# Square sums of q and k in two fp32r matmuls instead of one fp32 matmul, and an earlier weight split in the last chunk

## The chip, the cores and the metric

The kernel runs on one core of a Trainium2 chip. The metric is device time in microseconds of that core, the median of the runs of a kernel. The engines are TensorE (PE in the profile, its weight loads PEld), VectorE (DVE), ScalarE (ACT), GpSimd (POOL) and SyncE (SP), whose queue issues all DMAs here. Each engine works through its own list of instructions in order; they meet at semaphores.

## What is computed

One layer of a hybrid streaming encoder over a prompt of 2048 tokens and a sample of 64, in fp32, with a model width of 1024. A projection feeds three branches (GLA linear attention, a pooling mixer, gated DeltaNet), whose outputs are gated, merged and projected again. The change touches the DeltaNet input path:

```python
qkv, conv_buf_new = short_conv(gdn_qkv, conv_buf, gdn_conv)   # 4 taps, then SiLU; 1536 channels
cq, ck, cv = jnp.split(qkv, (GDN_KW, 2 * GDN_KW), axis=-1)     # 512 channels each, 4 heads of 128
q = l2norm(to_heads(cq, GDN_HEADS)) * (GDN_DK ** -0.5)         # l2norm: a * rsqrt(sum(a*a, -1) + EPS)
k = l2norm(to_heads(ck, GDN_HEADS))
v = to_heads(cv, GDN_HEADS)
```

and, at the end of the recurrence, the place where the branch projection `o @ wo` gets its first weights and its first inputs.

## The kernel before

The kernel has three phases. The project phase multiplies the normed input (tokens along the free axis, 2112 of them) with blocks of 128 columns of the projection weights. Operands of these products are kept as a high part, rounded to fp32r, and a low part, the difference: a product is three fp32r matmuls (high by high, high by low, low by high). A block is five token tiles (`PROJ_TILES`) of 416, 416, 448, 416 and 416 columns, each of 8 x 3 matmuls into one of two PSUM banks (`dense`); ScalarE or VectorE takes a tile out while TensorE fills the other bank (`act_free`, `dve_free`). GpSimd splits the weights of block f into `w_hi` and `w_lo` when block f-2 is finished (`weights.split`, L188 and L190).

Twelve of the blocks, numbers 0 to 11 of the convolution stage, are the channels of q, k and v: 0 to 3 are q, 4 to 7 are k, 8 to 11 are v, a head each. A **slot** is the time of one block on TensorE (`conv_project`). The order of work around it is written out by hand for each engine, and spans three slots:

- In slot b TensorE makes the tiles of block b (L393 to L395), and ScalarE copies each to a row `X` (`conv_block`, L659 to L664).
- When all five tiles of block b are copied, at the start of slot b+1, VectorE runs `conv(b)`: three copies of three elements for the cache (L938, L941), then four taps (L954, L956) into `Y`. Behind it in VectorE's queue come `conv_norm(b-1)` (L970, the row of block b-1 times its reciprocal norm) and `conv_silu(b)` (L965).
- In slot b+1, after its tile 2, ScalarE writes the sigmoid of `Y` to the row `T` (`conv_sigmoid`, L670), VectorE multiplies it in (`conv_silu`), and after tile 3 ScalarE writes the squares of the result to `T` (`squares`, L674).
- In slot b+2 TensorE sums the squares over the 128 channels by a matmul with a matrix of ones (`square_sums`, L494): the sums of tiles 0 and 1 ahead of tile 0 of the block, 2 and 3 ahead of tile 1, 4 ahead of tile 2. They alternate between two banks of `side`. ScalarE takes each sum out with a logarithm (`norm_logs`, L678, into `T`), and after the fifth makes the reciprocal root (`norm_exp`, L685 or L688). It then serves `conv_norm`.

Only blocks 0 to 7 (q and k) have squares, so sums stand in slots 2 to 9. `T` serves in turn for the sigmoid, the squares, the logs and the reciprocal norm.

The second phase, `chunk_phase`, runs the two recurrences in chunks of 128 tokens, and between their steps the late gate products (`gate_products`, six groups a chunk, each announced by `gate_ready`). In its last chunk, when TensorE has no gate product left, SyncE loads the first branch weights (`wo_ring`), the first branch outputs (`o_raw`) and the second weights (`load_in_chunk_phase`) into the room of the gate products' input. At the end of the chunk, behind `head_norm` and `gate_outputs`, `early_split.high` on ScalarE and `early_split.low` on VectorE split them into high and low parts, before the closing phase starts behind a barrier of all engines. The third phase, `closing_phase`, makes the branch projections (L2593 to L2595), the merge and the output projection.

Of the kernel before, what the change touches and what calls it, by code (L numbers as in the profile page):

```python
# [10 lines left out]
P = 128  # L11
# [118 lines left out]
class ChunkInputs:  # L130
# [5 lines left out]
    def __init__(self, nc, context, held):  # L136
        words = 2 * self.ROWS * P + 2 * HEADS * P
        self.bytes = context.enter_context(nc.sbuf_tensor("rows_then_inputs", [P, words], F32))
# [126 lines left out]
def project_phase(nc, d, hi, lo, consts, weights, first):  # L265


    with ExitStack() as ctx, Held(nc) as held:
# [11 lines left out]
        sig = first.at(rows[2], rows[3]).rearrange("p (s t) -> p s t", s=2)  # L280
        pool_w = first.at(rows[3], rows[4]).rearrange("p (g m) -> p g m", g=4)
        Y = sb("row_y", [P, 2, ROW])

# [61 lines left out]
        conv_silu_ready = sem("conv_silu_ready")  # L345
        squares_ready = sem("squares_ready")
        norm_ready = sem("norm_ready")
        qkv_ready = sem("qkv_ready")
# [8 lines left out]
        with nc.Block() as block:  # L357
            @block.gpsimd
            def _(pool):
# [8 lines left out]
                with pool.Fori(2, F_LATE // 2) as i:  # L368
                    for p in range(2):

                        pool.wait_ge(dense_ready, i * (2 * PROJ_TILES) + (p - 1) * PROJ_TILES)
                        weights.split(nc, pool, i, i * 2 + p, p)
                pool.wait_ge(dense_ready, (F_LATE - 2) * PROJ_TILES)
# [3 lines left out]
            def _(pe):  # L377
# [103 lines left out]
                def square_sums(j, odd):  # L481

                    def two(tile):

                        if tile == 0:
                            pe.wait_ge(squares_ready, j + 1)
                        if tile > 2:
                            return
                        for t in range(2 * tile, min(2 * tile + 2, PROJ_TILES)):
                            if isinstance(j, int) and j == 0 and t < 2:  # L490
                                pe.wait_ge(side_free, 6 * PROJ_TILES + t - 1)
                            else:
                                pe.wait_ge(norm_free, j * PROJ_TILES + (t - 1))
                            nc.tensor.matmul(side[:, (t + odd) % 2, 0:width(t)], ones, T[:, span(t)],  # L494
                                             start=True, stop=True).then_inc(side_ready, 1)
                    return two
# [33 lines left out]
            def _(act):  # L530
# [141 lines left out]
                def squares(j, p):  # L672
                    act.wait_ge(conv_silu_ready, j + 1)
                    nc.scalar.activation(T[:, 0:NT], Y[:, p, 0:NT], ACT.Square).then_inc(squares_ready, 1)  # L674

                def norm_logs(j, t, odd):
                    act.wait_ge(side_ready, j * PROJ_TILES + (6 * PROJ_TILES + t + 1))
# [13 lines left out]
                def conv_slot(j, p, normed=None, square=True):  # L691
# [6 lines left out]
                    for t in range(PROJ_TILES):  # L698
                        if normed is not None:
                            for u in range(2 * t, min(2 * t + 2, PROJ_TILES)):  # L700
                                norm_logs(j - 2, u, 1 - p)
                        if normed is not None and 2 * t + 1 == PROJ_TILES:
                            norm_exp(j - 2, normed)
# [6 lines left out]
                        if t == 3 and square:  # L710
                            squares(j - 1, 1 - p)

                act.wait_ge(halo_set, 1)

                act.wait_ge(side_free, 6 * PROJ_TILES)
                conv_slot(0, 1, square=False)
                conv_slot(1, 0)
# [38 lines left out]
            def _(dve):  # L756
# [174 lines left out]
                def conv(j, p, stored=None):  # L931
# [18 lines left out]
                    for i in range(4):  # L950
# [9 lines left out]
                        else:  # L960
                            ins.then_inc(conv_ready, 1)

                def conv_silu(j, p, last=False):
                    dve.wait_ge(conv_sig_ready, j + 1)
                    ins = nc.vector.tensor_tensor(Y[:, p, 0:NT], Y[:, p, 0:NT], T[:, 0:NT], ALU.mult)  # L965
                    ins.then_inc(qkv_ready if last else conv_silu_ready, 1)

                def conv_norm(j, p):
# [156 lines left out]
def chunk_phase(nc, d, consts, h_hi, h_lo, late, early_split, weights, first):  # L1125
# [17 lines left out]
    with ExitStack() as ctx, Held(nc) as held:  # L1143
# [134 lines left out]
        with nc.Block() as block:  # L1278
            @block.sync
            def _(sp):  # L1280
# [22 lines left out]

                def gate_traffic(c, half, next_half, swap=False):

# [4 lines left out]
                    for T in range(TILES):  # L1310
# [4 lines left out]
                        if swap and r == 1:  # L1315

                            sp.wait_ge(gate_ready, c * TILES + (T + 1))
                            load_h(t)
                        sp.wait_ge(gate_taken, c * TILES + (T + 3))
                        sp.dma_start(gates[:, bass.ds(c * 2 + (EARLY_GATES - 2 + r - half * LATE_GATES), 1),  # L1320
# [61 lines left out]
                store(CHUNKS - 1, CHUNKS - 2)  # L1382
                gate_traffic(CHUNKS, 1, None)


                sp.wait_ge(out_stored, 16 * 5)
                sp.wait_ge(outg_stored, 16 * 5)
                for q in range(2):
                    sp.wait_ge(gate_stored[q], 16 * ((CHUNKS // 2 + 1) * TILES // 2 + 1))
                late.load_in_chunk_phase(sp, d)  # L1390
                store_states(CHUNKS, "new_gdn_prompt", "new_gla_prompt")
# [254 lines left out]
            def _(act):  # L1646
# [49 lines left out]
                def chunk(this, then):  # L1696
# [148 lines left out]
            def _(dve):  # L1845
# [55 lines left out]
                def chunk(this, then):  # L1901
# [220 lines left out]
class EarlySplit:  # L2122
# [7 lines left out]
    def __init__(self, nc, held, weights_at, slot_at):  # L2130
# [12 lines left out]
        self.o_high, self.o_split = (held.add(nc.alloc_semaphore(n)) for n in ("o_high", "o_split"))  # L2143

    def high(self, act, nc, late):
        act.wait_ge(late.o_landed, 16)
        nc.scalar.copy(self.o_hi[0][:, :, :], late.o_raw[:, 0:4]).then_inc(self.o_high, 1)
        act.wait_ge(late.wo_landed[0], 16)
        nc.scalar.copy(self.wo_hi[:, :, :], late.wo_ring[:, 0]).then_inc(self.wo_high, 1)
        nc.scalar.copy(self.o_hi[1][:, :, :], late.o_raw[:, 4:8]).then_inc(self.o_high, 1)  # L2150

    def low(self, dve, nc, late):
        def difference(lo, raw, hi):
            return nc.vector.tensor_tensor(lo[:, :, :], raw, hi[:, :, :].bitcast(F32), ALU.subtract)
        dve.wait_ge(self.o_high, 1)
        difference(self.o_lo[0], late.o_raw[:, 0:4], self.o_hi[0]).then_inc(self.o_split, 1)
        dve.wait_ge(self.wo_high, 1)
        difference(self.wo_lo, late.wo_ring[:, 0], self.wo_hi).then_inc(self.wo_split, 1)

# [884 lines left out]
```

## Time and profile before

| | |
|---|---|
| median of 3 runs | 2467.62 us (2466.26 to 2468.43) |
| the profiled execution, device time | 2469.36 us |
| its span, first to last instruction | 2467.6 us |
| mean granted TensorE clock, share of full speed | 0.991 |
| TensorE busy | 2403.4 us, 97% of the span |
| VectorE, ScalarE, GpSimd busy | 1191.9, 714.0, 897.3 us (48%, 29%, 36%) |

Matmuls are pipelined, so a busy TensorE is one that has some matmul under way, and a matmul's duration is longer than the step from one start to the next. The step is what a matmul costs in a row of them. The granted clock is the TensorE clock that the chip let it have, as a share of full speed (1.00 is 2.4 GHz, 0.50 is 1.2 GHz). A share of busy time over the whole span says nothing of one stage; the stages here differ.

### The profile page before, as it was taken

How to read it: one execution, taken by the hardware profiler on the slowest of the kernel's cores; microseconds unless marked ns; L12 is line 12 of the kernel's file. 1: busy time of each engine (PE TensorE's matmuls, PEld its weight loads, DVE VectorE, ACT ScalarE, POOL GpSimd, SP SyncE). 2: the span in 40 equal slices, each digit the busy share in tenths (PEclk: the TensorE clock that was granted, in tenths of full speed). 3: DMA queues.
4: the chain of work that ended last, by engine and by line, in shares of the span. 5: the costliest groups of instructions: out<-in, count | busy, mean ns of one | idle time of the engine just before them, and what ended most of it. 6: DMA issues, size and time to landing. Idle time of an engine off the chain costs nothing. (4 is left out here: it accounts for less than half of the span.)

```text
span 2467.6 us, 37963 instructions
## 1 busy us (share of the span) xinstructions
PE 2403.4 (97%) x14719; PEld 2246.3 (91%) x14719; DVE 1191.9 (48%) x1955; ACT 714.0 (29%) x1439; POOL 897.3 (36%) x792
## 2 busy tenths in 40 slices
PE   7999999999999999999999999999999989999997
PEld 6989999999999999997999999899999989999786
DVE  5720111222466665005666666566666553325886
ACT  6311111111145441113233322333323242223433
POOL 1212112111112112215555665556655433334554
PEclk9999999999999999999999999999999999999999
DMA  5213422100111122141432234632343075554443
GB/s 169 76 70 113 193 78 78 44 35 35 70 45 60 52 91 86 56 139 51 132 91 86 80 107 127 221 86 80 94 122 100 33 265 210 191 174 145 136 160 116
DMA packets 192579, 265.00 MB, mean 107 GB/s; under 512 B 15072, under 2 KB 167920, under 8 KB 186992
## 3 DMA queue, kind: packets, MB, share of 16 engines
q1 hardware_dynamic: 192496, 263.86, 33.0%
q8 instruction: 57, 0.93, 0.2%
q14 instruction: 26, 0.21, 0.0%
HBM read 164.54 MB, written 99.29 MB: 107 GB/s over the span
## 5 line engine op out<-in xcount | busy, mean ns | idle before, releaser
L393 PE MATMUL dense<-h,w_hi 128*128 128x416 f32 (+1 forms) x1640 | 590.6, 360 | 0.0
L394 PE MATMUL dense<-h,w_hi 128*128 128x416 f32 (+1 forms) x1640 | 582.5, 355 | 0.0
L395 PE MATMUL dense<-h,w_lo 128*128 128x416 f32 (+1 forms) x1640 | 581.8, 355 | 0.0
L188 POOL TENSOR_TENSOR w_hi<-w_raw,zero 128x1024 fp32r<-128x1024 f32 x77 | 149.0, 1935 | 1091.5 <-PE dense L395 795.4
L1444 PE MATMUL gate_bank<-h,w_hi 128*128 128x352 f32 x1632 | 422.3, 340 | 0.0
L393 PEld LDWEIGHTS dense<-h,w_hi 128*128 128x128 f32 x1640 | 310.3, 189 | 13.4 <-issue 6.2
L394 PEld LDWEIGHTS dense<-h,w_hi 128*128 128x128 f32 x1640 | 308.9, 188 | 11.3 <-issue 4.5
L395 PEld LDWEIGHTS dense<-h,w_lo 128*128 128x128 f32 x1640 | 309.3, 189 | 7.1
L1444 PEld LDWEIGHTS gate_bank<-h,w_hi 128*128 128x128 f32 x1632 | 272.7, 189 | 8.8 <-issue 0.7
L1444 PE MATMUL gate_bank<-h,w_lo 128*128 128x352 f32 x816 | 263.7, 323 | 0.0
L2593 PE MATMUL y<-o_hi,wo_hi 128*128 128x352 f32 x576 | 187.9, 326 | 7.3 <-PEq L107 6.6
L190 POOL TENSOR_TENSOR w_lo<-w_raw,w_hi 128x1024 fp32r<-128x1024 f32 x77 | 188.1, 2442 | 6.0
L2595 PE MATMUL y<-o_hi,wo_lo 128*128 128x352 f32 x576 | 186.6, 324 | 0.0
L2594 PE MATMUL y<-o_lo,wo_hi 128*128 128x352 f32 x576 | 186.5, 324 | 0.0
L1822 POOL TENSOR_TENSOR gla_att<-gla_att,masked 128x256 f32<-128x256 f32 (+1 forms) x118 | 103.4, 877 | 159.1 <-DVE masked L1962 151.2
L1444 PEld LDWEIGHTS gate_bank<-h,w_lo 128*128 128x128 f32 x816 | 153.8, 188 | 0.0
L1710 ACT COPY X<-x_bank 64x256 f32<-64x256 f32 x164 | 60.2, 367 | 277.0 <-PE x_bank L1508 276.1
L2678 DVE TENSOR_TENSOR prod<-y,gate 128x1056 f32<-128x1056 f32 x48 | 60.3, 1256 | 140.7 <-PE y L2595 139.1
L2873 POOL TENSOR_TENSOR part<-prod 128x352 f32<-128x352 f32 x48 | 59.1, 1231 | 173.5 <-DVE prod L2678 173.5
L842 DVE SCALAR_TENSOR_TENSOR row_y<-dense,rows_then_inputs 128x416 f32<-128x416 f32 (+1 forms) x40 | 26.3, 658 | 198.3 <-ACT rows_then_inputs L627 198.3
L2593 PEld LDWEIGHTS y<-o_hi,wo_hi 128*128 128x128 f32 x576 | 108.9, 189 | 9.0 <-issue 6.8
L2594 PEld LDWEIGHTS y<-o_lo,wo_hi 128*128 128x128 f32 x576 | 108.9, 189 | 0.0
(266 smaller groups left out, 4104.1 us busy)
## 6 DMA issues: line engine op xcount, KB each, us to landing
w_raw<-in_w_in SPq DMA_DIRECT2D x77, 512.0 KB, 5.9
rows_then_inputs<-scratch_feat SPq DMA_DIRECT2D x16, 1856.0 KB, 9.4
scratch_feat<-row_y SPq DMA_DIRECT2D x28, 1056.0 KB, 4.9
gate<-scratch_gates SPq DMA_DIRECT2D x11, 2112.0 KB, 8.7
scratch_gates<-gate_row SPq DMA_DIRECT2D x102, 176.0 KB, 1.8
o_raw<-scratch_branch_out SPq DMA_DIRECT2D x6, 2112.0 KB, 13.1
scratch_h_second<-h SPq DMA_DIRECT2D x2, 4224.0 KB, 19.4
h<-scratch_h_second SPq DMA_DIRECT2D x6, 1408.0 KB, 7.7
```

The lines of the kernel that those rows point to most:

```text
L188: nc.gpsimd.tensor_tensor(self.hi[:, p], raw, zeros, ALU.add).then_inc(self.high_ready, 1)
L190: nc.gpsimd.tensor_tensor(self.lo[:, p], raw, self.hi[:, p].bitcast(F32), ALU.subtract).then_inc(self.split_ready, 1)
L393: nc.tensor.matmul(out, w_hi[:, p, k], hi.tile(k, t), start=(k == 0), stop=False)
L394: nc.tensor.matmul(out, w_hi[:, p, k], lo.tile(k, t), start=False, stop=False)
L395: mm = nc.tensor.matmul(out, w_lo[:, p, k], hi.tile(k, t), start=False, stop=(k == KD - 1))
L1444: mm = matmul(gate_bank[:, T % 2, 0:TW], w[:, slot(r), k], h[:, k, t * TW:(t + 1) * TW], start=(k == 0 and part == 0), stop=(k == KD - 1 a ...
L1710: last = copy(X[a:a + HALF], x_bank[a:a + HALF, :, a:a + HALF])
L1822: ins = tt(own, own, halves_packed(masked[0:n, :, l, 0:n // 2], s), ALU.add)
L2593: nc.tensor.matmul(out, wo_hi[m][:, k], h, start=(k == 4 * b), stop=False)
L2594: nc.tensor.matmul(out, wo_hi[m][:, k], l, start=False, stop=False)
L2595: mm = nc.tensor.matmul(out, wo_lo[m][:, k], h, start=False, stop=(k == 4 * b + 3))
L2678: nc.vector.tensor_tensor(prod[:, m % 2], y[:, m % 2, :, 0:BT], g, ALU.mult).then_inc(y_gated, 1)
```

## The change

Each square sum, one fp32 matmul of the ones by the squares, becomes two fp32r matmuls that add into the same bank: the ones by the high part of the squares, and the ones by the low part. The ones are copied once to an fp32r tile. ScalarE makes the high parts (`square_high`, a copy into one of two slots, `sq_hi`), VectorE the low parts (`square_low`, squares less high part, written in the place of the squares in `T`). ScalarE makes highs 0 and 1 right behind the squares, highs 2 and 3 behind the logs 0 and 1 of the next slot, and high 4 behind the logs 2 and 3. VectorE has the five lows in `conv_silu`, behind the product. TensorE waits for each low by itself (`sq_split`), no longer for the squares at once.

In the last chunk, SyncE issues the late loads when TensorE's last gate product is ready, ahead of its wait for ScalarE's copy of the last gates, and without its wait for gate stores. ScalarE casts the first branch weights ahead of the two head norms, VectorE subtracts ahead of the two output scalings; in `high` and `low` they fall away, and what is left there are the branch outputs. (`split_blocks`, also in the diff, wraps the same loop in a function.)

```diff
 def project_phase(nc, d, hi, lo, consts, weights, first):
...
+        SQ_SLOTS = 2
...
+        sq_hi = rounded_at("sq_hi", first.bytes_at + 4 * rows[2], SQ_SLOTS * SIG_W) \
+            .rearrange("p (s t) -> p s t", s=SQ_SLOTS)
+        sq_lo = rounded_at("sq_lo", first.bytes_at + 4 * rows[1], NT)
+        ones_r = rounded_at("ones_r", first.bytes_at + 4 * rows[3], P)
...
                     def two(tile):
-                        if tile == 0:
-                            pe.wait_ge(squares_ready, j + 1)
...
                         for t in range(2 * tile, min(2 * tile + 2, PROJ_TILES)):
...
-                            nc.tensor.matmul(side[:, (t + odd) % 2, 0:width(t)], ones, T[:, span(t)],
-                                             start=True, stop=True).then_inc(side_ready, 1)
+                            pe.wait_ge(sq_split, j * PROJ_TILES + t + 1)
+                            nc.tensor.matmul(side[:, (t + odd) % 2, 0:width(t)], ones_r[:, :],
+                                             sq_hi[:, t % SQ_SLOTS, 0:width(t)], start=True, stop=False)
+                            nc.tensor.matmul(side[:, (t + odd) % 2, 0:width(t)], ones_r[:, :], sq_lo[:, span(t)],
+                                             start=False, stop=True).then_inc(side_ready, 1)
...
+                def square_high(j, t):
+                    act.wait_ge(squares_ready, j + 1)
+                    last = max(u for u in range(PROJ_TILES) if u % SQ_SLOTS == t % SQ_SLOTS)
+                    before = (j - 1) * PROJ_TILES + last if t < SQ_SLOTS else j * PROJ_TILES + (t - SQ_SLOTS)
+                    if not isinstance(j, int) or before >= 0:
+                        act.wait_ge(side_ready, before + 6 * PROJ_TILES + 1)
+                    nc.scalar.copy(sq_hi[:, t % SQ_SLOTS, 0:width(t)],
+                                   T[:, span(t)]).then_inc(sq_high, 1)
...
                             for u in range(2 * t, min(2 * t + 2, PROJ_TILES)):
                                 norm_logs(j - 2, u, 1 - p)
+                            for u in range(2 * t + 2, min(2 * t + 4, PROJ_TILES)):
+                                square_high(j - 2, u)
...
                         if t == 3 and square:
                             squares(j - 1, 1 - p)
+                            for u in range(SQ_SLOTS):
+                                square_high(j - 1, u)
...
+                def square_low(j, t):
+                    dve.wait_ge(sq_high, j * PROJ_TILES + t + 1)
+                    nc.vector.tensor_tensor(sq_lo[:, span(t)], T[:, span(t)],
+                                            sq_hi[:, t % SQ_SLOTS, 0:width(t)].bitcast(F32), ALU.subtract).then_inc(sq_split, 1)
...
                 def conv_silu(j, p, last=False):
...
                     ins.then_inc(qkv_ready if last else conv_silu_ready, 1)
+                    if not last:
+                        for t in range(PROJ_TILES):
+                            square_low(j, t)
...
 def chunk_phase(nc, d, consts, h_hi, h_lo, late, early_split, weights, first):
+                        if then is not None and T == TILES - 1:
+                            then()
...
-                gate_traffic(CHUNKS, 1, None)
-                sp.wait_ge(out_stored, 16 * 5)
-                sp.wait_ge(outg_stored, 16 * 5)
-                for q in range(2):
-                    sp.wait_ge(gate_stored[q], 16 * ((CHUNKS // 2 + 1) * TILES // 2 + 1))
-                late.load_in_chunk_phase(sp, d)
+                def load_late():
+                    sp.wait_ge(gate_ready, (CHUNKS + 1) * TILES)
+                    sp.wait_ge(out_stored, 16 * 5)
+                    sp.wait_ge(outg_stored, 16 * 5)
+                    late.load_in_chunk_phase(sp, d)
+                gate_traffic(CHUNKS, 1, None, then=load_late)
...
+                    if then is None:
+                        early_split.high_weights(act, nc, late)
...
+                    if then is None:
+                        early_split.low_weights(dve, nc, late)
```

## Rows read from the trace of the kernel before

**Rows 1.** By source line, L494: duration in ns; below, idle us and times.

```profile
L494 PE MATMUL side<-rows_then_inputs,constants x80: 510/512/539, 691.4 to 889.4; 128*128 128x416 f32 x64, 128*128 128x448 f32 x16
...
  issue: 5.5, 32
```

**Rows 2.** Timeline of TensorE, one convolution slot: start us, us, instruction [idle before].

```profile
744.50 1.56 PE L494 MATMUL side<-rows_then_inputs,constants 128*128 128x416 f32 x4
...
746.09 0.35 PE L394 MATMUL dense<-h,w_hi 128*128 128x416 f32 x1
746.28 0.35 PE L395 MATMUL dense<-h,w_lo 128*128 128x416 f32 x1
...
771.03 0.51 PE L494 MATMUL side<-rows_then_inputs,constants 128*128 128x416 f32 x1
```

**Rows 3.** Timeline of ScalarE, the same slot.

```profile
741.91 1.97 ACT L674 ACTIVATE rows_then_inputs<-row_y 128x2112 f32<-128x2112 f32 x1 [1.21 <-DVE row_y L965]
...
750.63 0.51 ACT L659 COPY rows_then_inputs<-dense 128x416 f32<-128x416 f32 x1 [2.95 <-PE dense L395]
751.39 1.31 ACT L678 ACTIVATE rows_then_inputs<-side,rows_then_inputs 128x448 f32<-128x448 f32 x2 [0.24 <-PE side L494]
...
764.05 1.97 ACT L670 ACTIVATE rows_then_inputs<-row_y 128x2112 f32<-128x2112 f32 x1
```

**Rows 4.** Timeline of VectorE, the same slot.

```profile
745.42 1.33 DVE L938 COPY rows_then_inputs<-rows_then_inputs 128x3 f32 x1 [3.54 <-ACT rows_then_inputs L664]
746.89 2.42 DVE L941 COPY conv_out<-rows_then_inputs 128x3 f32 x2
749.22 1.44 DVE L954 TENSOR_SCALAR row_y<-rows_then_inputs 128x2048 f32<-128x2048 f32 x2
750.80 7.93 DVE L956 SCALAR_TENSOR_TENSOR row_y<-rows_then_inputs,row_y 128x2048 f32<-128x2048 f32 x6
760.06 2.36 DVE L970 TENSOR_TENSOR row_y<-row_y,rows_then_inputs 128x2112 f32<-128x2112 f32 x1 [1.33 <-ACT rows_then_inputs L685]
766.05 2.36 DVE L965 TENSOR_TENSOR row_y<-row_y,rows_then_inputs 128x2112 f32<-128x2112 f32 x1 [3.63 <-ACT rows_then_inputs L670]
```

**Rows 5.** By source line, closing stage's fp32r casts and subtractions: ns min/median/max.

```profile
L2453 ACT CAST a_hi<-m_raw x32: 602/620/624, 2287.6 to 2437.8; 128x512 fp32r<-128x512 f32 x32
...
L2701 DVE TENSOR_TENSOR a_lo<-m_raw,a_hi x32: 677/680/2592, 2290.6 to 2440.5; 128x512 fp32r<-128x512 f32 x32
```

**Rows 6.** Timeline of GpSimd, the same slot.

```profile
744.84 1.89 POOL L188 TENSOR_TENSOR w_hi<-w_raw,zero 128x1024 fp32r<-128x1024 f32 x1 [22.25 <-PE dense L395]
746.81 2.41 POOL L190 TENSOR_TENSOR w_lo<-w_raw,w_hi 128x1024 fp32r<-128x1024 f32 x1
```

**Rows 7.** By source line, L941: the convolution's two cache copies.

```profile
L941 DVE COPY conv_out<-rows_then_inputs x24: 154/1258/2383, 670.6 to 952.1; 128x3 f32<-128x3 f32 x12, 128x3 f32 x12
```

**Rows 8.** Timeline of the closing stage, GpSimd and VectorE.

```profile
2320.78 2.41 POOL L2869 TENSOR_TENSOR x_again<-normed,x_again 128x1024 f32<-128x1024 f32 x1 [6.40 <-DVE normed L2745]
...
2321.16 2.59 DVE L2701 TENSOR_TENSOR a_lo<-m_raw,a_hi 128x512 fp32r<-128x512 f32 x1
```

**Rows 9.** Windows: us, busy of each engine (instructions), PEclk, DMA share, GB/s.

```profile
1111.00:1114.00 3.00, 0.00 (x0) 0.00 (x0) 0.79 (x4) 1.35 (x2) 0.00 (x0) 1.00 0.16 60
...
1999.00:2003.00 4.00, 3.83 (x13) 3.86 (x14) 3.97 (x3) 2.74 (x2) 0.00 (x0) 0.50 0.76 235
2004.00:2010.00 6.00, 6.00 (x40) 6.00 (x39) 2.61 (x2) 5.21 (x4) 0.00 (x0) 1.00 1.02 365
```

**Rows 10.** Timeline of TensorE, start of the closing phase.

```profile
1999.17 0.63 PE L2593 MATMUL y<-o_hi,wo_hi 128*128 128x352 f32 x1 [6.59 <-PEq L107]
```

**Rows 11.** Timeline of all engines, end of the last chunk.

```profile
1979.24 0.32 PE L1444 MATMUL gate_bank<-h,w_lo 128*128 128x352 f32 x1
...
1982.56 0.34 SPq L2094 DMA_DIRECT2D wo_ring<-in_wo  x1
...
1995.99 1.75 DVE L2154 TENSOR_TENSOR wo_lo<-wo_ring,wo_hi 128x1536 fp32r<-128x1536 f32 x1
```

More of the change, by code:

```diff
@@ L137, in __init__ @@
         words = 2 * self.ROWS * P + 2 * HEADS * P
+        self.bytes_at = (nc.sbuf_base + 31) // 32 * 32
         self.bytes = context.enter_context(nc.sbuf_tensor("rows_then_inputs", [P, words], F32))
@@ L281, in project_phase, with rounded_at @@
         pool_w = first.at(rows[3], rows[4]).rearrange("p (g m) -> p g m", g=4)
+        SQ_SLOTS = 2
+        assert rows[3] + P <= rows[4]
+        def rounded_at(name, offset, words):
+            pad = offset % 32 // 4
+            tile = nc.alloc_sbuf_tensor_at(name, [P, pad + words], F32R, offset=offset - 4 * pad)
+            return tile[:, pad:pad + words]
+        sq_hi = rounded_at("sq_hi", first.bytes_at + 4 * rows[2], SQ_SLOTS * SIG_W) \
+            .rearrange("p (s t) -> p s t", s=SQ_SLOTS)
+        sq_lo = rounded_at("sq_lo", first.bytes_at + 4 * rows[1], NT)
+        ones_r = rounded_at("ones_r", first.bytes_at + 4 * rows[3], P)
         Y = sb("row_y", [P, 2, ROW])
@@ L346, in project_phase @@
         squares_ready = sem("squares_ready")
+        sq_high, sq_split = sem("sq_high"), sem("sq_split")
         norm_ready = sem("norm_ready")
@@ L367, in _, with split_blocks @@
                     weights.split(nc, pool, 1, 2 + p, p)
[L368 to L372, printed above, removed]
+                def split_blocks(first_pair, last_pair):
+                    with pool.Fori(first_pair, last_pair) as i:
+                        for p in range(2):
+                            pool.wait_ge(dense_ready, i * (2 * PROJ_TILES) + (p - 1) * PROJ_TILES)
+                            weights.split(nc, pool, i, i * 2 + p, p)
+                split_blocks(2, F_LATE // 2)
                 pool.wait_ge(dense_ready, (F_LATE - 2) * PROJ_TILES)
@@ L711, in conv_slot @@
                             squares(j - 1, 1 - p)
+                            for u in range(SQ_SLOTS):
+                                square_high(j - 1, u)
                 act.wait_ge(halo_set, 1)
                 act.wait_ge(side_free, 6 * PROJ_TILES)
+                nc.scalar.copy(ones_r[:, :], ones)
                 conv_slot(0, 1, square=False)
@@ L1302, in good, with gate_traffic @@
                     sp.sem_inc(h_good[t], CHUNKS // 2)
-                def gate_traffic(c, half, next_half, swap=False):
+                def gate_traffic(c, half, next_half, swap=False, then=None):
                     if next_half is not None:
@@ L2143, in __init__, with high_weights @@
         self.o_high, self.o_split = (held.add(nc.alloc_semaphore(n)) for n in ("o_high", "o_split"))
+    def high_weights(self, act, nc, late):
+        act.wait_ge(late.wo_landed[0], 16)
+        nc.scalar.copy(self.wo_hi[:, :, :], late.wo_ring[:, 0]).then_inc(self.wo_high, 1)
     def high(self, act, nc, late):
@@ L2147, in high, with low_weights @@
         nc.scalar.copy(self.o_hi[0][:, :, :], late.o_raw[:, 0:4]).then_inc(self.o_high, 1)
-        act.wait_ge(late.wo_landed[0], 16)
-        nc.scalar.copy(self.wo_hi[:, :, :], late.wo_ring[:, 0]).then_inc(self.wo_high, 1)
         nc.scalar.copy(self.o_hi[1][:, :, :], late.o_raw[:, 4:8]).then_inc(self.o_high, 1)
+    def low_weights(self, dve, nc, late):
+        dve.wait_ge(self.wo_high, 1)
+        nc.vector.tensor_tensor(self.wo_lo[:, :, :], late.wo_ring[:, 0], self.wo_hi[:, :, :].bitcast(F32),
+                                ALU.subtract).then_inc(self.wo_split, 1)
     def low(self, dve, nc, late):
-        def difference(lo, raw, hi):
-            return nc.vector.tensor_tensor(lo[:, :, :], raw, hi[:, :, :].bitcast(F32), ALU.subtract)
         dve.wait_ge(self.o_high, 1)
-        difference(self.o_lo[0], late.o_raw[:, 0:4], self.o_hi[0]).then_inc(self.o_split, 1)
-        dve.wait_ge(self.wo_high, 1)
-        difference(self.wo_lo, late.wo_ring[:, 0], self.wo_hi).then_inc(self.wo_split, 1)
+        nc.vector.tensor_tensor(self.o_lo[0][:, :, :], late.o_raw[:, 0:4], self.o_hi[0][:, :, :].bitcast(F32),
+                                ALU.subtract).then_inc(self.o_split, 1)
 PRODUCTS = 7
```

## The prediction

> **What bounds the kernel now.** I read the page first, for the share of each engine, then the timeline of each engine over one convolution slot. TensorE is the bound almost everywhere, and in the convolution stage it waits for nobody: its 80 records of square sums (eight rows of q and k, five sums each, two records to a sum) stood idle only for "issue", 5.5 us over 32 of them [rows 1]. So what TensorE does there counts in full, as long as its inputs come in time.
>
> One slot lasts from the first square sum of a block to the first of the next, 744.50 to 771.03, 26.53 us [rows 2]. Two fp32 sums cost 1.40: from 744.50 to the second matmul of the block at 746.09, less one normal step of 0.19 [rows 2]. Five cost about 3.55, the middle one being 448 wide; the block itself keeps 22.97.
>
> Behind TensorE runs a chain nearly as long. VectorE starts the convolution of the block just finished at 745.42 and ends its taps at 758.73; then come the norm at 760.06, ScalarE's sigmoid at 764.05, VectorE's product at 766.05, and in the same place a slot earlier ScalarE's squares, 741.91 to 743.88 [rows 3, 4]. Squares end 0.62 before TensorE wants them. That small slack is what the reader is to keep: anything over it becomes idle time of TensorE.
>
> **The sums, part by part.** A sum becomes two fp32r matmuls. The nearest row is the fp32r step of the projection, 0.19 for 416 columns [rows 2], so 0.38 a sum (about 0.41 for 448), 1.95 a slot against 3.55: 1.60 saved in each of eight slots, 13 us in all, if nothing makes TensorE wait. The floor of that price is nothing saved (a sum stays at 0.70), the ceiling is this.
>
> The high parts are five ScalarE copies of 416 elements. The nearest row is a cast of 512 at 620 ns [rows 5]; I take 0.53, at most 0.62. The low parts are five VectorE subtractions; a subtraction of 512 into fp32r takes 677 to 680 ns undisturbed and up to 2592 [rows 5]; I take 0.52, at most 0.68 undisturbed.
>
> **Where they stand in the queues.** This decides the case. VectorE gets all five lows in its queue behind the product of block j and ahead of the convolution of block j+1. Highs 2 and 3 come only in the next slot, behind the logs of sums 0 and 1, since they reuse the two slots of the high parts; high 4 comes behind the logs of sums 2 and 3. Sum 2 stands behind tile 0 of the next block in TensorE's queue. So low 4, and with it the convolution, cannot start before TensorE has done a whole tile of the next block. What is queued behind low 4 is conv, norm, product; squares, highs 0 and 1 wait for these, and TensorE's next slot for lows 0 and 1.
>
> I follow it from S, when TensorE starts sum 0. Low 1 is 0.55 behind low 0, so tile 0 starts at S+0.95 and ends at S+5.5 (24 steps of 0.19). Sum 2 gives its result at S+6.1. ScalarE copies tile 0 first (0.51), does logs 2 and 3 (1.31 for the pair [rows 3]) until 7.55, high 4 until 8.1; low 4 ends at S+8.65. Now the convolution starts 8.65 into the slot; before it was 0.92 (745.42 less 744.50).
>
> The convolution gets shorter where it is moved to. Its first three instructions copy 3 elements each and take 1.33 and 2.42 us [rows 4]. They end when GpSimd's two weight-split instructions end: 744.84 plus 1.89 is 746.73, 746.81 plus 2.41 is 749.22 [rows 4, 6]; the third copy, undisturbed, takes 0.154 [rows 7]. Later in the slot GpSimd is idle, so I price the copies at 0.5 together and the rest at 749.22 to 758.73, 9.51: 10.0, with 13.3 (as now) as the other end. Then S+18.7; norm 2.36, S+21.1; sigmoid 1.97, S+23.1; product 2.36, S+25.5; squares 1.97, S+27.5; high 0, S+28.1; each with some 0.05 of signalling.
>
> Low 0 is ready to start at S+28.1, but meanwhile GpSimd has started. TensorE ends its block at S+0.95+22.97+0.79+0.38 = S+25.1, GpSimd follows 0.25 later, splits until S+29.75. What a subtraction of two SBUF operands does beside it is seen in the last stage: one started at 2321.16 while GpSimd ran 2320.78 to 2323.19, and took 2.59, ending 0.56 after it [rows 8]. So low 0 ends at S+30.2 and the next S is at S+30.25. The same would come out with low 0 let in between the two GpSimd instructions, since then low 1 is the one held. The Trainium skill ("SBUF — State Buffer", section "SBUF: two separate sides") says that VectorE with two SBUF inputs and GpSimd take one port pair as an exclusive lock, the loser blocked for the whole instruction; it is the rule that speaks against putting these subtractions there, and by it the slot is this one, while without a lock it would be the 28.65 of the chain. The trace has it as the rule does.
>
> **The clock.** In each slot TensorE now stands idle from S+25.1 to S+30.25, 5.1 us. A gap of that length is not in the trace. After 6.59 idle the granted clock was 0.50 from 1999 to 2003 and 1.00 from 2004 [rows 9, 10], so half speed lasted 3.8 to 4.8 us after work resumed; with a stop of 3.0 and a little more it stayed 1.00 [rows 9]. 5.1 is nearer to 6.59. The half-speed stretch costs half of itself, 1.9 to 2.4; I take 2.1, all of it ahead of low 4 and of the block's end, so it lengthens the slot to 32.35. The Trainium skill ("TensorE: Matmul & The Clock Gate", "Part 1: The HAM clock gate") calls the throttled clock the default, released by activity; by it too the clock would fall here.
>
> **The last chunk.** The loads for the closing phase no longer wait for ScalarE's last gate copy but for TensorE's last gate product, which ends at 1979.56; they went out at 1982.56 [rows 11]: 3.0 earlier. The weight subtraction (1.75 at 1995.99, the last of VectorE in the phase [rows 11]) moves into idle time of VectorE ahead of the output scaling. TensorE resumes at 1999.17 [rows 10]. The gain is at most 3.0, at least nothing (the cast now stands ahead of the head norms and may delay them); I take 1.2, most of the 1.75, because the stores of the last outputs end near there.
>
> **The sum.** Seven slots pass between the first square sum and that of the eighth block. The first start is not late (squares ready well ahead, clock full): 30.25. The other six: 32.35 each. Together 224.35 against 7 x 26.53 = 185.71: +38.6. The eighth slot has no wait behind it: 0.95+22.97+0.79+0.38+2.1 = 27.2 against 26.53, +0.7. Later blocks have no squares and their slack recovers. Less 1.2: +38.1. On the profiled execution's own 2469.4 (its span is 2467.6) that gives 2507.5; the median of the runs stands 1.7 lower, so 2505.7.
>
> **Rivals.**
> *The clock stays full* through 5.1 us of idling: seven slots of 30.25, the eighth 25.1: +26.0-1.4-1.2 = +23.4, 2491. For it: the shorter stop in [rows 9].
> *GpSimd does not hold the lows*, or they slip past it: 28.65 for the first slot, 30.75 for six: +27.4+0.7-1.2 = +26.9, 2494.5. Against it: the 2.59 in [rows 8].
> *The moved convolution stays as long as now* (13.3) and the two lows on the chain take a doubled price: 32.9 and six of 35.0; then the eighth block's sigmoid holds ScalarE's copy of tile 3 and the next block waits 2.2 more: +57.2+2.9-1.2 = +58.9, 2526.5. Against it: the 0.154 in [rows 7].
> *Faster:* the convolution is not held, because low 4 is done within 0.92 of the slot's start plus the chain's slack (1.3 of VectorE's wait ahead of the norm, 0.6 at the squares), so some 2.8; then only TensorE counts: -13-1.2 = -14, 2453. Against it: sum 2 is queued behind 4.55 us of tile 0. It would need sums whose lows do not stand in front of the convolution.
>
> **Chances.** Forecast 0.48; full clock 0.18; no hold 0.12; long convolution 0.15; faster 0.04; the rest, other mixtures, 0.03. The first three alone lie in 2487 to 2512; I reach to 2525, to take in most of the fourth, which leaves about 0.15 out. A change under 0.2% could not be told from none here. Faster 0.04, same 0.03, slower 0.93.
>
> **What would show it.** Right: VectorE idle some 6 us in each of slots 3 to 9 ahead of the low 4 and the convolution's start at about S+8.7 (S+10.8 at half clock); the three small copies short; the subtraction of tile 0 ending just after GpSimd's split; TensorE idle about 5 us at each of seven block ends, granted clock 0.50 after it; slots of 30 to 32.5. The two fp32r matmuls of a sum 0.19 apart. Wrong: slots near 25, TensorE never idle at the block's end, or a convolution that starts at the slot's start as now. A slot of 33 or more would say that a price on the chain is too low.

## The result, and the profile after

The changed kernel takes 2508.58 us (median of four runs, 2505.85 to 2520.86) against 2468.02 (2466.26 to 2469.63): 1.0169 times as long by the estimate over all runs, 95% interval 1.0156 to 1.0182 (the medians alone give 1.0164). The forecast was 2505.7. The profiled execution is the shortest of the four, 2505.85, with a span of 2504.1, 36.5 above that of before.

Mean clock of the core, and the whole-span row of TensorE's granted clock in 40 slices:

```profile
core 0: 2504.1 us, clock 0.984
```

```profile
PEclk9999999999999889999999999999999999999999
```

The clock was 0.991 before. The two slices marked 8 lie at 814 to 939 us, in the convolution stage, and the difference is read there. Timeline of TensorE, one slot (start, us, instruction, idle before), to set beside [rows 2]:

```profile
783.79 0.72 PE L512 MATMUL side<-sq_hi,ones_r 128*128 128x416 f32 x1 [4.90 <-DVE sq_lo L1001]
784.31 0.55 PE L514 MATMUL side<-sq_lo,ones_r 128*128 128x416 f32 x1
...
790.04 0.35 PE L414 MATMUL dense<-h,w_lo 128*128 128x416 f32 x1
...
791.93 0.36 PE L512 MATMUL side<-sq_hi,ones_r 128*128 128x448 f32 x1
...
797.22 0.35 PE L512 MATMUL side<-sq_hi,ones_r 128*128 128x416 f32 x1
...
811.32 0.35 PE L414 MATMUL dense<-h,w_lo 128*128 128x416 f32 x1
816.66 0.71 PE L512 MATMUL side<-sq_hi,ones_r 128*128 128x416 f32 x1 [4.99 <-DVE sq_lo L1001]
```

A sum is now two matmuls, and in a row of full speed they are one normal step each (0.19, 0.20 for 448 columns). But the slot, from 783.79 to 816.66, lasts 32.87 instead of 26.53, and each of the last six of the eight slots opens with a stop of 4.90 to 5.08 us. After it the steps are 0.35 instead of 0.19, until 789.8. That is some 6 us; in the slots that start at 752.20, 816.66 and 881.55 it is some 3.5, and these are the shorter ones (31.6 to 31.9, the others 32.9 and more). VectorE in the same slot, which answers to [rows 4]:

```profile
786.68 1.13 DVE L1001 TENSOR_TENSOR sq_lo<-rows_then_inputs,sq_hi 128x448 fp32r<-128x448 f32 x2 [2.44 <-ACT sq_hi L703]
794.12 0.59 DVE L1001 TENSOR_TENSOR sq_lo<-rows_then_inputs,sq_hi 128x416 fp32r<-128x416 f32 x1 [6.32 <-ACT sq_hi L703]
794.83 0.17 DVE L973 COPY rows_then_inputs<-rows_then_inputs 128x3 f32 x1
795.13 0.30 DVE L976 COPY conv_out<-rows_then_inputs 128x3 f32 x2
795.50 1.45 DVE L989 TENSOR_SCALAR row_y<-rows_then_inputs 128x2048 f32<-128x2048 f32 x2
797.10 7.93 DVE L991 SCALAR_TENSOR_TENSOR row_y<-rows_then_inputs,row_y 128x2048 f32<-128x2048 f32 x6 [0.15 <-DVE row_y L989]
804.96 2.35 DVE L1014 TENSOR_TENSOR row_y<-row_y,rows_then_inputs 128x2112 f32<-128x2112 f32 x1
809.34 2.36 DVE L1006 TENSOR_TENSOR row_y<-row_y,rows_then_inputs 128x2112 f32<-128x2112 f32 x1 [2.04 <-ACT rows_then_inputs L690]
814.30 2.81 DVE L1001 TENSOR_TENSOR sq_lo<-rows_then_inputs,sq_hi 128x416 fp32r<-128x416 f32 x2 [2.60 <-ACT sq_hi L703]
```

VectorE is ready at 787.8 and idles 6.32 us before low 4 (794.12); the convolution's first copy starts at 794.83, 11.04 behind the slot's start, where it was 0.92 (9.65 to 12.47 in slots two to seven). The copies, 1.33 and 2.42 before, take 0.17 and 0.30. Then come norm, product and, at 814.30, lows 0 and 1: 2.81 us for two, when a low by itself takes 0.59. What ran beside them, on GpSimd ([rows 6] before), and ScalarE's highs:

```profile
811.85 1.89 POOL L189 TENSOR_TENSOR w_hi<-w_raw,zero 128x1024 fp32r<-128x1024 f32 x1 [28.55 <-PE dense L414]
813.82 2.35 POOL L191 TENSOR_TENSOR w_lo<-w_raw,w_hi 128x1024 fp32r<-128x1024 f32 x1
```

```profile
793.55 0.54 ACT L703 CAST sq_hi<-rows_then_inputs 128x416 fp32r<-128x416 f32 x1
...
813.73 0.98 ACT L703 CAST sq_hi<-rows_then_inputs 128x416 fp32r<-128x416 f32 x2
```

High 0 is there at 814.3, but low 0 ends only when GpSimd's second split instruction has (813.82 and 2.35 more: 816.17), and the sum starts at 816.66. Windows of the same slots, as in [rows 9]:

```profile
784.00:789.00 5.00, 5.00 (x15) 4.77 (x16) 1.37 (x3) 2.10 (x4) 0.00 (x0) 0.50 0.01 3
790.00:811.00 21.00, 21.00 (x112) 20.50 (x111) 14.08 (x14) 9.23 (x11) 0.00 (x0) 1.00 0.14 48
817.00:820.00 3.00, 3.00 (x10) 2.85 (x10) 0.56 (x2) 2.10 (x4) 0.00 (x0) 0.50 0.00 0
```

The end of the last chunk, which answers to [rows 10, 11] (timelines of all engines):

```profile
2016.94 0.34 SPq L2144 DMA_DIRECT2D wo_ring<-in_wo  x1
...
2024.12 1.76 DVE L2206 TENSOR_TENSOR wo_lo<-wo_ring,wo_hi 128x1536 fp32r<-128x1536 f32 x1 [3.24 <-ACT wo_hi L2197]
...
2035.45 0.36 SPq L2144 DMA_DIRECT2D wo_ring<-in_wo  x1
```

```profile
2016.59 0.32 PE L1490 MATMUL gate_bank<-h,w_lo 128*128 128x352 f32 x1
...
2035.64 0.63 PE L2647 MATMUL y<-o_hi,wo_hi 128*128 128x352 f32 x1 [5.70 <-PEq L107]
```

From TensorE's last gate product to its first matmul of the closing phase 19.05 us pass, 19.93 before: 0.9 less. The loads go out 3.0 earlier and VectorE ends 1.7 earlier, but SyncE's last store of the outputs is issued 16.50 behind the last gate product as before (16.51), and it is now among the last things ahead of the barrier; that this store is the limit was not tested.

### The profile page after: what moved, and what is told of

Its sections match the earlier page's. It is cut to its first block and busy times, and to the rows that moved or that the text cites. A ratio compares the mean times of both kernels' runs of the same rounds, so it can differ in the third digit from the quotient of the medians.

```text
span 2504.1 us, 38131 instructions
## 1 busy us (share of the span) xinstructions
PE 2408.5 (96%) x14719; PEld 2259.6 (90%) x14719; DVE 1199.8 (48%) x1995; ACT 728.6 (29%) x1480; POOL 895.3 (36%) x792
## 5 line engine op out<-in xcount | busy, mean ns | idle before, releaser
L412 PEld LDWEIGHTS dense<-h,w_hi 128*128 128x128 f32 x1640 | 314.1, 192 | 10.0 <-issue 1.8
L413 PEld LDWEIGHTS dense<-h,w_hi 128*128 128x128 f32 x1640 | 312.5, 191 | 7.9 <-issue 0.6
```

Of the source, the lines that this page charges most:

```text
L412: nc.tensor.matmul(out, w_hi[:, p, k], hi.tile(k, t), start=(k == 0), stop=False)
L413: nc.tensor.matmul(out, w_hi[:, p, k], lo.tile(k, t), start=False, stop=False)
```

## The experiments

Each ratio is to the kernel before on the same chip (its medians there: 2468.9 in the first four, 2469.6 in the next four, 2469.4 in the last two). "Slots" are the distances from one first sum to the next in the profiled execution, without the first one. Differences below are between medians.

| run | us | ratio, 95% interval | slots, us |
|---|---|---|---|
| before | 2468.02 | 1 | 26.53 |
| after | 2508.58 | 1.0169 (1.0156 to 1.0182) | 31.59 to 34.52 |
| e1 split moved | 2491.73 | 1.0090 (1.0073 to 1.0107) | 29.30 to 31.13 |
| e2 four highs | 2478.74 | 1.0040 (1.0026 to 1.0055) | 27.77 to 29.34 |
| e3 four highs, split moved | 2465.01 | 0.9983 (0.9974 to 0.9993) | 26.05 to 26.17 |
| e4 stop filled | 2496.79 | 1.0109 (1.0092 to 1.0126) | 30.22 to 30.73 |
| e5 before, split moved | 2467.49 | 0.9999 (0.9989 to 1.0008) | 26.53 |
| e6 before, last chunk alone | 2468.14 | 1.0000 (0.9991 to 1.0009) | 26.53 |
| e7 before, stop of 4.7 | 2527.87 | 1.0241 (1.0223 to 1.0260) | 33.45 to 34.25 |
| e8 before, stop of 2.2 | 2500.00 | 1.0128 (1.0112 to 1.0143) | 30.49 to 30.68 |
| e9 e3, table load early | 2457.01 | 0.9953 (0.9940 to 0.9967) | 25.20 to 25.21 |
| e10 split moved and filled | 2487.01 | 1.0071 (1.0056 to 1.0087) | 29.02 to 29.56 |

The theory of the prediction has three parts: a convolution that waits for low 4, lows that GpSimd holds, and a clock that falls behind the stops. The rivals are that the added work is simply too much for ScalarE and VectorE, and that one of the parts does nothing.

**e1, the weight split moved away from lows 0 and 1.**

For blocks 28 to 35 of the whole projection, which are blocks 3 to 10 of this stage, on GpSimd (the loop around it is left out):

```diff
-                pool.wait_ge(dense_ready, i * (2 * PROJ_TILES) + (p - 1) * PROJ_TILES)
+                pool.wait_ge(sq_split, i * (2 * PROJ_TILES) + (p - 28) * PROJ_TILES + 4)
                 weights.split(nc, pool, i, i * 2 + p, p)
```

> The changed kernel with one thing moved: GpSimd splits the weights of a convolution block behind the fourth low part of the slot, where VectorE idles for 6 us anyway, instead of at the end of TensorE's block. By the theory of the prediction the convolution stays late (it still waits for low 4, behind a whole tile), but lows 0 and 1 are no longer held by GpSimd: they should take about 0.6 us each instead of 2.7 to 2.9 together, and TensorE should stop 3.9 us instead of 5.0. From the chain as measured after (low 4 starts at S+8.1 at full clock or S+10.3 at half, and S of the next slot is 20.85 behind that) slots are 28.95 if the clock stays full through a stop of 3.9, then the seven slots take 203 instead of 223.6 and the kernel some 2486; or 31.15 with the half-clock stretch, some 2499. Rival: GpSimd is not what holds the lows (the subtraction is simply slow where it stands); then lows, slots and time stay as they are, 2507.

Measured 2491.73, between the two times named. VectorE's timeline of one slot, and GpSimd's:

```profile
812.31 1.09 DVE L1005 TENSOR_TENSOR sq_lo<-rows_then_inputs,sq_hi 128x416 fp32r<-128x416 f32 x2 [2.60 <-ACT sq_hi L707]
...
820.67 1.54 DVE L1005 TENSOR_TENSOR sq_lo<-rows_then_inputs,sq_hi 128x416 fp32r<-128x416 f32 x1 [3.46 <-ACT sq_hi L707]
822.13 0.15 DVE L977 COPY rows_then_inputs<-rows_then_inputs 128x3 f32 x1
```

```profile
817.39 1.89 POOL L189 TENSOR_TENSOR w_hi<-w_raw,zero 128x1024 fp32r<-128x1024 f32 x1 [26.61 <-DVE sq_lo L1005]
819.36 2.40 POOL L191 TENSOR_TENSOR w_lo<-w_raw,w_hi 128x1024 fp32r<-128x1024 f32 x1
```

Lows 0 and 1 take 1.09 together, so GpSimd was what held them. The stop fell to 3.08 to 4.22, and the convolution is as late as ever. The clock stayed at 1.00 behind one stop of the seven (the one at 812.96, 3.28 us) and fell behind the other six. In that one slot, shown here, the moved split holds low 4 instead (1.54; 0.59 in the other six), and so it does in the first slot, which has no stop ahead of it (2.31): at full clock the move does not take the hold away altogether.

**e2, four places for high parts; the fifth sum stays fp32.**

```diff
-        SQ_SLOTS = 2
+        HIGHS = 4
...
+                            if t == HIGHS:
+                                pe.wait_ge(squares_ready, j + 1)
+                                nc.tensor.matmul(side[:, (t + odd) % 2, 0:width(t)], ones, T[:, span(t)],
+                                                 start=True, stop=True).then_inc(side_ready, 1)
+                                continue
...
-                            for u in range(2 * t + 2, min(2 * t + 4, PROJ_TILES)):
-                                square_high(j - 2, u)
...
-                            for u in range(SQ_SLOTS):
+                            for u in range(HIGHS):
                                 square_high(j - 1, u)
```

> The changed kernel with four places for high parts instead of two, so that highs 0 to 3 and lows 0 to 3 all follow the squares directly, and the fifth sum left as one fp32 matmul of the squares: no low part waits for a sum of the next slot any more. GpSimd's split stays at the end of TensorE's block. Theory (the convolution is late because low 4 waits behind a tile): the convolution starts at about S+1.7 instead of S+8.7 to S+10.3, and what is left is the hold of low 0 or 1 by GpSimd, a stop of 0 to 4.7 us; slots between 25.2 and 29, the kernel between 2458 and 2485, I expect 2472. Rival (it is the mere work of highs and lows on ScalarE and VectorE that lengthens the slot; here it is four fifths of it): slots stay above 31 and the kernel near 2500.

Measured 2478.74, 9.8 above before instead of 40.6: 31 us of the 41 are gone with the wait for low 4. They are not the price of that wait alone, since most of the stops and of the half-speed stretches behind them went with it (the clock fell in two of the seven slots). It is not the mere work, four fifths of which is still there. VectorE's timeline:

```profile
772.89 6.03 DVE L1004 TENSOR_TENSOR sq_lo<-rows_then_inputs,sq_hi 128x416 fp32r<-128x416 f32 x4 [2.61 <-ACT sq_hi L709]
778.85 0.16 DVE L976 COPY rows_then_inputs<-rows_then_inputs 128x3 f32 x1
...
789.70 2.36 DVE L1017 TENSOR_TENSOR row_y<-row_y,rows_then_inputs 128x2112 f32<-128x2112 f32 x1 [0.65 <-ACT rows_then_inputs L720]
```

The four lows take 6.03 us (2.13 undisturbed, in e3), since GpSimd's two instructions run 773.15 to 777.95 through the middle of them; TensorE stops 0.5 us ahead of sum 0 and 1.6 ahead of sum 1. The time is 6.7 above the 2472 that I expected, and in the range.

**e3, the same with the split moved between convolution, norm and product.**

For the same blocks, on GpSimd, where `done` is the count that it waited for so far and `low` a wait of its own ahead of the split's second instruction:

```diff
-                pool.wait_ge(dense_ready, done)
-                weights.split(nc, pool, i, i * 2 + p, p)
+                pool.wait_ge(dense_ready, done + 2)
+                weights.split(nc, pool, i, i * 2 + p, p, low=(dense_ready, done + 3))
```

> The same with GpSimd's split of the convolution stage moved too: the high half of the weights behind tile 1 of the block before (VectorE should be idle between convolution and norm there), the low half behind tile 2 (between norm and product). Theory: both causes are gone, TensorE never waits at a block's end, a slot is its own work: 22.97 + 4 x 0.38 + 0.04 + 0.70 = 25.23 instead of 26.53 before. Eight slots save 10.4, the last chunk 1.0: 2457, faster than both kernels. Rival (the extra work itself is too much for the chain): some slots stay longer than 26.53 and the kernel is not below 2468.

Measured 2465.01, faster than both kernels by its interval, but by 4 us and not by 11: slots are 26.1, not 25.2. Timelines of ScalarE and TensorE:

```profile
784.88 0.53 ACT L693 COPY rows_then_inputs<-dense 128x448 f32<-128x448 f32 x1 [2.18 <-PE dense L423]
785.43 1.28 ACT L704 ACT_TABLE_LOAD   x1
786.72 1.97 ACT L704 ACTIVATE rows_then_inputs<-row_y 128x2112 f32<-128x2112 f32 x1
...
791.12 1.97 ACT L708 ACTIVATE rows_then_inputs<-row_y 128x2112 f32<-128x2112 f32 x1 [1.21 <-DVE row_y L1016]
793.13 1.89 ACT L716 CAST sq_hi<-rows_then_inputs 128x416 fp32r<-128x416 f32 x4
```

```profile
794.34 0.46 PE L526 MATMUL side<-sq_hi,ones_r 128*128 128x416 f32 x1 [0.47 <-DVE sq_lo L1011]
```

A stop of 0.47 is left. Ahead of it stands an unbroken chain: tile 2's copy, a table load of 1.28 (785.43), the sigmoid, VectorE's product, the squares, high 0, low 0. Before, with slots of 26.53, the same chain, as far as the squares, had 0.62 to spare; it is the bound of a shorter slot. This step the expectation had missed.

**e9, that table load asked for earlier.**

```diff
                             norm_exp(j - 2, normed)
+                            nc.scalar.preload_act_table_set("sigmoid_and_others")
```

> The version with four highs and the moved split, and one ScalarE instruction moved: the load of the sigmoid's table (1.28 us) is asked for right behind the reciprocal root of a slot, where ScalarE idles for 2.2 us, instead of behind the copy of tile 2. In that version TensorE still stops 0.47 to 0.57 us in seven slots, and the chain that ends there runs tile 2's copy, table load, sigmoid, product, squares, high 0, low 0. Theory: that chain becomes 1.28 shorter, the stops are gone, slots are 25.6 instead of 26.07: 7 x 0.5 = 3.5 us less, 2461.5. Rival (the chain runs over the norm or over VectorE's convolution instead): stops and slots stay, 2465.

Measured 2457.01, 0.5% below before. ScalarE's timeline, and TensorE's first sums of two slots:

```profile
780.20 1.28 ACT L746 ACT_TABLE_LOAD   x1
782.36 0.53 ACT L693 COPY rows_then_inputs<-dense 128x448 f32<-128x448 f32 x1 [0.88 <-PE dense L423]
782.79 1.98 ACT L704 ACTIVATE rows_then_inputs<-row_y 128x2112 f32<-128x2112 f32 x1
```

```profile
765.98 0.35 PE L526 MATMUL side<-sq_hi,ones_r 128*128 128x416 f32 x1
...
791.19 0.35 PE L526 MATMUL side<-sq_hi,ones_r 128*128 128x416 f32 x1
```

The load now lies in ScalarE's idle time, TensorE has no stop in the stage, and a slot is 25.21, which is the work alone: 22.97 + 4 x 0.38 + 0.04 + 0.70 = 25.23. The gain over e3, 8 us between medians, is more than the 3.5 expected. By the traces slots fell by 0.89 and not by the 0.5 of the stop. The stop of 0.47 is counted from the end of a matmul that lasts 0.35 in steps of 0.19, so it delays sum 0 by 0.64; sum 1 also comes 0.37 behind sum 0 and no longer 0.50, where it had waited for low 1, and the block's first matmul 0.38 behind sum 1 instead of 0.49: 0.87 together. Seven such slots are 6.2; the rest is no more than executions of one kernel differ. The Trainium skill ("ScalarE: Activation LUTs", section "What ACT_TABLE_LOAD costs") gives 1283 ns for the load and about as much again for a drain; the rows of e3 have the 1.28 and no drain: the copy ahead ends 0.02 before the load, the sigmoid starts 0.01 behind it.

**e4, the stop filled.**

```diff
+                            if t == 0:
+                                for n in range(24):
+                                    nc.tensor.matmul(side[:, odd, 0:width(0)], w_hi[:, 1 - odd, 0], hi.tile(0, 0),
+                                                     start=True, stop=True)
                             pe.wait_ge(sq_split, j * PROJ_TILES + t + 1)
```

> The changed kernel with 24 matmuls more in each of the eight blocks that have square sums: they stand ahead of the wait for low 0, write a bank that the sum then overwrites, and nobody reads them. They fill about 4.5 of the 5.0 us that TensorE stands still. Theory: the half-clock stretch belongs to that stop, so with the stop filled the clock stays at 1.00 and slots are 30.25 instead of 31.6 to 33.1: six slots by some 2.0 us and the eighth by as much, 2507 - 13 = 2494, faster by added work. Rival (the half-clock stretch is hidden behind the chain or does not come from the stop): the time stays at 2507 or grows by some of the 8 x 4.5 us.

Measured 2496.79: 192 matmuls more, and 11.8 us less. Windows of 6 us behind the start of two slots:

```profile
725.00:731.00 6.00, 5.59 (x30) 5.25 (x29) 1.83 (x3) 2.11 (x4) 0.26 (x1) 1.00 0.00 0
755.00:761.00 6.00, 5.44 (x29) 5.14 (x29) 2.21 (x4) 2.21 (x5) 0.13 (x1) 1.00 0.00 0
```

The clock is 1.00 there, where it was 0.50 in the changed kernel, and slots are 30.22 to 30.73. The Trainium skill ("TensorE: Matmul & The Clock Gate", "Part 1: The HAM clock gate") has the clock follow TensorE's activity; the trace agrees, with 1.00 in these windows against 0.50 in those of the kernel after.

**e10, both: split moved, 16 matmuls in the stop.**

The edit of e1, and ahead of the wait for low 0:

```diff
+                                for n in range(16):
+                                    nc.tensor.matmul(side[:, odd, 0:width(0)], w_hi[:, 1 - odd, 0], hi.tile(0, 0),
+                                                     start=True, stop=True)
```

> The changed kernel with both of its lesser causes taken away at once: GpSimd's split moved behind low 3, and 16 unread matmuls (3.1 us) in the stop ahead of the sums. What is left is the late convolution alone. Theory: full clock, lows not held, slots of about 29.0 to 29.3, as the two slots at full clock of the run with the moved split alone; seven of them 204, the eighth 25.1: 2468 + 18.5 - 1.4 - 0.9 = 2484. If the two causes overlap, so that one of them has nothing left to take, it stays at 2492, the time with the moved split alone.

Measured 2487.01, 3 above the 2484 expected. What is left is 17.6 us: the late convolution, with a hold of low 4. The two causes overlap: filling takes 12 off, moving 17, both 22, not 29. Part of that is low 4, which the moved split holds at full clock (1.38 to 1.54 in seven slots of eight here, 1.45 at 787.31; 0.59 in six of eight in e1); the rest of the overlap was not taken apart. Slots are 29.02 to 29.56; less the 0.86 of low 4's hold they would be some 28.4, an estimate.

**e5, the split moved in the kernel before.** The edit is that of e3.

> The kernel before with nothing changed but the place of GpSimd's split in the convolution stage: high half behind tile 1, low half behind tile 2 of the block before. Theory: the three small copies ahead of the convolution are held by that split and would fall from 3.8 us to about 0.5, the convolution would end 3.3 us earlier, and the time would not move, since TensorE's own work sets the slot (26.53): within 0.2% of 2468. Rival (the split's place matters to the kernel by itself, then the gain of the run with four highs and a moved split would not belong to the sums): several us faster or slower.

Measured 0.9999: no difference. The convolution's copies take 0.17 and 0.30 there, and the slot remains 26.53. The gain of e3 is not the split's own.

**e6, the last chunk alone.** The part of the diff in the chunk phase, on the kernel before.

> The kernel before with the last-chunk part of the change alone (earlier late loads, split of the first branch weights ahead of head norms and output scaling), square sums in fp32 as before. The stretch from TensorE's last gate product to its first matmul of the closing phase was 19.93 us before and should be about 1.0 shorter: 2467, which is within what can be told from no change. The prediction had 1.2 of at most 3.0.

Measured 1.0000, with an interval of 2 us to either side. In its trace the stretch from the last gate product (1978.60) to the first matmul of the closing phase (1997.64) is 19.04, 0.9 shorter than before; that is less than the runs can tell.

**e7 and e8, a stop by itself, in the kernel before.**

```diff
                         if tile == 0:
                             pe.wait_ge(squares_ready, j + 1)
+                            pe.wait_ge(w_split, j + (F_CONV + 4))
```

(e8 waits for `weights.high_ready` in its place.)

> The kernel before, fp32 sums, with one wait more: in the eight slots with sums TensorE waits ahead of the first sum until GpSimd has finished the weight split that follows the block's end (0.25 + 1.89 + 0.08 + 2.41 + 0.05 = 4.7 us). Nothing else is changed, and the work on VectorE and ScalarE has slack. It prices a stop by itself. If a stop of this length costs only itself: 8 x 4.7 = 37.6, 2506. If the granted clock falls to 0.50 behind it, as in the changed kernel behind stops of 4.9 to 5.1, some 2 us more per slot: 8 x 6.7 = 54, 2522. I expect the second.

> The same with TensorE waiting for the first half of that split only: a stop of 0.25 + 1.89 + 0.05 = 2.2 us in each of eight slots. A stop of 3.0 in the trace of before left the clock at 1.00, so it should cost itself alone: 8 x 2.2 = 17.6, 2485.6. If any stop costs a half-clock stretch, about 2500.

Measured 2527.87 and 2500.00. e7 is the case expected, 6 us above the 2522: eight stops of 4.53 to 4.75 are 37 us, and 21 more are the clock, 2.6 a stop. e8 is not: eight stops of 2.1 to 2.3 are 17.7 us, the time grew by 30.4. TensorE's timeline and windows of e8:

```profile
722.92 2.45 PE L495 MATMUL side<-rows_then_inputs,constants 128*128 128x416 f32 x4 [2.23 <-POOL w_hi L188]
```

```profile
692.00:700.00 8.00, 6.07 (x29) 5.44 (x30) 7.69 (x7) 2.71 (x5) 4.04 (x2) 1.00 0.01 2
723.00:727.00 4.00, 4.00 (x10) 2.78 (x11) 3.84 (x5) 1.22 (x2) 2.09 (x1) 0.57 0.03 6
728.00:750.00 22.00, 22.00 (x111) 20.53 (x110) 11.06 (x8) 10.66 (x11) 0.00 (x0) 1.00 0.21 73
754.00:757.00 3.00, 3.00 (x8) 2.07 (x7) 3.00 (x3) 1.21 (x2) 1.81 (x1) 0.55 0.02 5
```

Behind the first stop (2.32, ending at 693.93) and the eighth (2.23, ending at 906.36) the clock stayed at 1.00. Behind the six between it fell to 0.50 for some 3 us: their slots are 30.49 to 30.68, where 26.53 + 2.2 would be 28.73, so 1.8 to 1.9 each.

## Why the prediction was right

Here S is the start of a slot's first sum, as in the prediction.

**What bounds the kernel.** Right, and more plainly than I read it: the 5.5 us of idle time in [rows 1] are those of the weight loads; the matmuls of the sums had none.

**The price of the sums.** Right: two steps of 0.19 instead of 0.70. It was worth nothing here and shows in e9, where slots fall by 1.32.

**The convolution behind low 4.** Right. The convolution started at S+11.0 in the slot shown, at S+9.7 to S+12.5 in six (forecast 10.8 with a half-clock stretch), and at full clock at S+8.2 to S+8.6 (e4, forecast 8.65); VectorE was idle 6.3 ahead of low 4 (forecast some 6). e2, which takes this wait away, gives back 31 of 41 us, stops and clock included; where only this wait is left, with a hold of low 4, it costs 17.6 (e10).

**The shorter convolution.** Right: from the first copy at 794.83 to the norm at 804.96 it took 10.1, forecast 10.0; the "long convolution" rival is out. e5 shows the hold of the copies to be free in the kernel before.

**GpSimd's hold.** Right in place: low 0 and low 1 took 2.65 to 3.44 together in the slots read, beside the split, and 1.09 without it (e1). At the end of the first slot low 0 came through early and low 1 was held, which the prediction had allowed for: the stop is in two pieces, 2.57 ahead of sum 0 and 2.03 ahead of sum 1. So the first slot is 27.86 instead of 30.25 and the second 34.51, together 62.37, forecast 62.60. The Trainium skill's exclusive lock ("SBUF — State Buffer", "SBUF: two separate sides") is what these rows look like. The sizes came out: from the third slot on, slots at full clock are 30.2 to 30.3 with the hold (e4), and by the estimate from e10 some 28.4 without, forecast 30.25 and 28.65.

**The clock.** Right in sign and size: the five slots behind the second average 32.24, forecast 32.35, and the same five of e4, at full clock, 30.27; so 2.0 a slot, forecast 2.1. The 2.1 came from a half-speed stretch of 3.8 to 4.8 us, and it was some 3.5 in one slot and some 6 in the next. What I argued it from was wrong: I took [rows 9] to say that a stop of 3.0 and a little more leaves the clock alone, and e8 has it fall behind stops of 2.2. The stop of [rows 9] itself, 3.26 us up to 1114.22, was the exception: the other eleven traces have a stop of 3.17 to 3.61 in the same place, and in each of them the clock fell to 0.50 there. Windows behind it, of the kernel before and of e6, where the stop is 3.26 too:

```profile
1114.30:1117.60 3.30, 3.30 (x25) 2.97 (x24) 0.59 (x4) 0.14 (x2) 0.00 (x0) 1.00 0.38 80
```

```profile
1116.20:1119.50 3.30, 3.30 (x17) 2.92 (x16) 1.34 (x9) 1.21 (x6) 0.00 (x0) 0.50 0.52 107
```

For shorter stops the same argument would have given the wrong answer; that the stops here were near 5 us was this step's luck.

**The sum.** Seven slots took 223.58 (689.83 to 913.41; forecast 224.35, before 185.74): +37.84. The eighth slot, to the first product of the chunk phase's gates (1114.37 before, 1151.85 after: +37.48; the start of the eighth slot stood at +36.24), +1.2, forecast 0.7. Last chunk -0.9, forecast -1.2. The first sum came 1.60 earlier in this execution than in that of before; nothing in the prediction answers to that. The runs without a stop or a fill ahead of it have it at 690.2 to 692.1, so most of it lies within the spread of the opening. Together 37.8 + 1.2 - 0.9 - 1.6 = 36.5, the difference of the spans. The median lies 2.7 above the profiled execution, where before it lay 1.3 below, so that the median grew by 40.6, forecast 38.1.

## What to carry to other kernels

Work that is moved off the bounding engine must not stand in an in-order queue ahead of something that is needed sooner: here one subtraction, which waited for a buffer that TensorE frees a tile later, held the next convolution for 10 us, and the saved 0.32 us a sum was gone many times over. Before a bound is lowered, look what stands 0.6 us behind it: the same saving paid (0.5%) once the buffers, GpSimd's split and a table load were out of that chain, and each of the three steps, taken in this order, brought some of it (2478.7, 2465.0, 2457.0). A stop of TensorE can cost more than its length (2.6 us more each in e7); matmuls that nobody reads can be cheaper than the stop (11.8 us less in e4).

## What was not expected of the hardware

The length of a stop does not decide by itself whether the clock falls. Stops of 2.1 to 2.3, one in each slot, were followed by a clock of 0.50 in six of eight cases (e8), a stop of 3.28 in e1 was not, and of seven pairs of 0.5 and 1.6 in e2 two were (719 to 722 and 804 to 807). Executions of one kernel differ by it as well: the four of the changed kernel had mean clocks of 0.976 to 0.984, and the one with 0.976 was the longest (2520.86). What decides was not found out here.
